# A hybrid attention and expert step on one core: 115 no-operations leave TensorE's queue, and the softmax normalisation of each head moves from ScalarE to VectorE

## The chip, the cores and the metric

The kernel runs on one core of one Trainium2 chip. The metric is device time in microseconds (us) of one execution. Three runs of the kernel before gave 3775.26, 3769.67 and 3772.39 us, median 3772.39.

## The reference, cut to what matters

One layer over 256 context tokens and 1024 latent tokens, width 2048, all in fp32. Each group of tokens goes through a modulated norm, one input projection into eight attention heads (two key/value heads) and four pooling groups, one output projection, and sixteen experts that each choose their tokens.

```
h = modulate(rmsnorm(x, norm_mix), sh1, sc1)
q, k, v, p = split(h @ w_in)
# per head: scores over a local window of up to 3 blocks of 128 and 512 cached keys, plus one sink logit
p_attn = softmax(concat([s_loc, s_ctx, sink]))
attn = p_attn[loc] @ v_local + p_attn[ctx] @ v_cached
mix = concat([attn, pool_mixer(p)]) @ w_out
x = x + g1 * mix
h = modulate(rmsnorm(x, norm_ffn), sh2, sc2)
# expert choice: the top tokens of each expert, silu(xs @ w_gate) * (xs @ w_up) @ w_down, scattered back
x = x + g2 * expert_choice_ffn(h)
y = rmsnorm(x, norm_final)
```

## The kernel before

The program is written engine by engine, each engine with its own instruction stream and explicit semaphores; nothing reorders it. Weights come in pieces of 1 MB by SyncE's queue; ScalarE makes a rounded high part of each (L800, L990) and VectorE the low part (L1061, L1298), and TensorE multiplies three combinations of high and low parts (two in the experts).

Four stretches follow each other. The first, to about 910 us, streams `w_ada` and `w_in` for the modulation rows and the input projection. Then come three token chunks (`CH`, index `tc`): four blocks of 128 latent tokens, four more, and two blocks of context tokens; each chunk does its attention and pooling, then its output projection. The last stretch is a loop over the sixteen experts (L721 on TensorE, `pe.Fori`): one body of instructions in memory, run sixteen times with a branch back at its end. A tail of final norms follows it.

Attention is a list of units. For each block b there is one unit that transposes the queries, eight head units, and one or two units of the pooling mixer. The four engines walk the list in step, with software pipelining. In TensorE's slot k stand the scores of head k (L594, L597), the product with the values of head k-2 (L619), and the transposes of the probabilities of head k-1 (L634). VectorE adds the masks to the scores (L1152, L1155), takes the row maximum (L1156) and makes the exponential's bias of it (L1157), then copies a part of the transposed probabilities of the head before (L1186). ScalarE takes the exponential with the row sum beside it (L902), the exponential of the sink (L905), and copies the other part of the transposed probabilities of the head before (L924). After each fourth head, ScalarE (L929) and VectorE (L1192) also split the attention output into its high and low part. Then VectorE adds the sink to the sum (L1198) and takes the reciprocal (L1199), signals `sum_ok`, and ScalarE scales the probabilities in place (L933) and signals `p_ok`. TensorE's transposes of that head wait for `p_ok`. GpSimd works on the pooling windows (L1517 to L1526) in the same time, and issues the small loads and stores.

The probabilities of a head are 896 numbers wide in each of 128 partitions in most latent blocks (`128x896`), 768 in the first and the last block, and 256 in the context chunk. They lie in a tile `pp` of the arena `arena_cd`, under which name the trace shows them, as it does most tiles of the attention; `sm` holds the small statistics.

TensorE's stream begins with 115 no-operations (L540, L541), each of which only counts a semaphore that nobody waits for. The first real instruction (L544) stands behind them and waits for the constants.

Of the kernel before, what the change touches and what calls it, by code (L numbers as in the profile page):

```python
# [63 lines left out]
NSPL_F = 4  # L64
KF, CF = 8, 256
NADA = 6 * D // CC
PE_PAD = 115
PIECES_E = 2 * (D // P // KF) * (FE // CF) + (FE // P // KF) * (D // CF)


# [94 lines left out]
def hybrid_backbone_step(nc, t, o):  # L165

    ctx = ExitStack()
    with ctx:
        def sem(name):
            return ctx.enter_context(nc.semaphore(name))  # L170
# [179 lines left out]
        ms_ok = sem("ms_ok")  # L350
        h_tr, h_32, h_hi, h_lo = sem("h_tr"), sem("h_32"), sem("h_hi"), sem("h_lo")
        stg_ok, stg_out = sem("stg_ok"), sem("stg_out")
        rtab_in, pe_pad = sem("rtab_in"), sem("pe_pad")
        dve_step, pool_step = sem("dve_step"), sem("pool_step")
        kv_in, q_in, unit_pe = sem("kv_in"), sem("q_in"), sem("unit_pe")
        copied, m_hi, masked, exped, sank = sem("copied"), sem("m_hi"), sem("masked"), sem("exped"), sem("sank")
        sum_ok = sem("sum_ok")
        p_ok, p_tr, pt_a, pt_v, pv_ok, o_hi, o_lo = (sem(n) for n in ("p_ok", "p_tr", "pt_a", "pt_v", "pv_ok", "o_hi", "o_lo"))
        pin_in, mixed = sem("pin_in"), sem("mixed")
        dtab_in, x1_in, dtab_ok = sem("dtab_in"), sem("x1_in"), sem("dtab_ok")  # L360
# [26 lines left out]
        def heads_by(k):  # L387
            return HEADS_BEFORE[k] if k < n_units else n_heads
# [7 lines left out]
        def kind(k):  # L396
            return UNITS[k][1] if 0 <= k < n_units else None

        def in_chunk(k, tc):
            return unit_start[tc] <= k < unit_end[tc]  # L400

        def keys(tc, b):

            loc, ml, mr = local_blocks(tc, b)
            ctx_n = 0 if CH[tc][2] else PAST // P
            return ctx_n, [ctx_n + k for k in loc], ml, mr
# [60 lines left out]
        def _(pe):  # L467
# [69 lines left out]
                last.then_inc(used, 1)  # L537


            for _ in range(PE_PAD):  # L540
                pe.nop().then_inc(pe_pad, 1)  # L541
            pe.wait_ge(consts_in, 16 * N_CONST)
            pe.wait_ge(cond_in, 48)
            nc.tensor.transpose(PS[:, 0, 0:48], cond_r[0:48, :], ident[0:48, 0:48]).then_inc(cond_tr, 1)  # L544
# [245 lines left out]
        def _(act):  # L790
# [99 lines left out]
            for tc, (t0, nt, cond) in enumerate(CH):  # L890
                for k in range(unit_start[tc], unit_end[tc] + 2):
                    if k < unit_end[tc] and kind(k) == "H":
                        _, _, b, h = UNITS[k]
                        hc = heads_by(k)
                        cn, loc, _, _ = keys(tc, b)
                        w = (cn + len(loc)) * P
                        hc_now, w_now = hc, w
                        pair = 2 * (k % 2)
                        act.wait_ge(masked, hc + 1)
                        if hc >= 2:  # L900
                            act.wait_ge(p_tr, hc - 1)
                        nc.scalar.activation(pp[:, hc % 2, 0:w], PS[:, pair:pair + 2, :].rearrange("p a b -> p (a b)")[:, 0:w],  # L902
                                             ACT.Exp, bias=sm[:, hc % 2, 1:2], scale=SCALE,
                                             accum_out=sm[:, hc % 2, 2:3]).then_inc(exped, 1)
                        nc.scalar.activation(sm[:, hc % 2, 3:4], sinks[:, 0, h:h + 1], ACT.Exp,  # L905
                                             bias=sm[:, hc % 2, 1:2]).then_inc(sank, 1)
                    if k < unit_end[tc] and kind(k) == "M":
                        gi = UNITS[k][3]
                        pair = 2 * (k % 2)
                        act.wait_ge(unit_pe, k + 1)  # L910
                        for m in range(2):
                            ct = 2 * gi + m
                            nc.scalar.activation(ahi[:, NH + ct, 0:nt * P], PS[:, pair + m, 0:nt * P], ACT.Copy,
                                                 scale=pscale[:, ct:ct + 1]).then_inc(m_hi, 1)
                    if in_chunk(k - 1, tc) and kind(k - 1) == "H":
                        hc = heads_by(k - 1)
                        cn, loc, _, _ = keys(tc, UNITS[k - 1][2])
                        act.wait_ge(p_tr, hc + 1)
                        if hc >= 2:
                            act.wait_ge(pv_ok, hc - 1)  # L920
                        w = min(4, cn + len(loc))
                        if cn == 0:
                            w = 1
                        nc.scalar.activation(pT[:, hc % 2, 0:w, :], PS[:, 4, 0:w * P].rearrange("p (a b) -> p a b", a=w),  # L924
                                             ACT.Copy).then_inc(pt_a, 1)
                    if in_chunk(k - 2, tc) and kind(k - 2) == "H" and UNITS[k - 2][3] % 4 == 3:
                        _, _, b, h = UNITS[k - 2]
                        act.wait_ge(pv_ok, heads_by(k - 2) + 1)
                        nc.scalar.activation(ahi[:, h - 3:h + 1, b * P:(b + 1) * P],  # L929
                                             PS[:, 6 + h // 4, :].rearrange("p (a b) -> p a b", a=4), ACT.Copy).then_inc(o_hi, 1)  # L930
                    if k < unit_end[tc] and kind(k) == "H":
                        act.wait_ge(sum_ok, hc_now + 1)
                        nc.scalar.activation(pp[:, hc_now % 2, 0:w_now], pp[:, hc_now % 2, 0:w_now], ACT.Copy,  # L933
                                             scale=sm[:, hc_now % 2, 5:6]).then_inc(p_ok, 1)
                if tc == 2:
                    act.wait_ge(aff_tr, 1)
                    act.wait_ge(h2_out, 16 * ST)
                    act.wait_ge(x1_out, 16 * 8)
                    nc.scalar.activation(affT[:, 0:NS], PS[0:NE, 2:4, :].rearrange("p a b -> p (a b)"), ACT.Copy).then_inc(affT_ok, 1)

                def squares(cc):
                    for m in range(nt):
                        act.wait_ge(x1_ok, x1_by(tc, cc) - nt + m + 1)
                        n = 4 * (4 * tc + cc) + m if tc < 2 else 32 + 2 * cc + m
                        if n:
                            act.wait_ge(sq2_ok, n)
                        nc.scalar.activation(junk2, x1[:, m, cc * CC:(cc + 1) * CC], ACT.Square,
                                             accum_out=ss2[:, t0 + m, cc:cc + 1]).then_inc(sq2_ok, 1)

                for cc in range(4):  # L950
                    for kg in range(4):
                        split_hi()
                        if kg == 2 and cc:
                            squares(cc - 1)
                squares(3)
                act.wait_ge(ms2_ok, tc + 1)
                nc.scalar.activation(rs2[:, 1, t0:t0 + nt], rs2[:, 0, t0:t0 + nt], ACT.Sqrt).then_inc(root2_ok, 1)

                def router_exp(i):
                    act.wait_ge(lmax_ok, i + 1)  # L960
                    nc.scalar.activation(aff[:, i, :], PS[:, 6 + i % 2, 0:NE], ACT.Exp, bias=rs2[:, 4, i:i + 1],
                                         accum_out=rs2[:, 5, i:i + 1]).then_inc(lexp_ok, 1)

                for i in range(t0, t0 + nt):
                    for q in range(4):
                        n = 4 * i + q
                        act.wait_ge(h2_tr, n + 1)
                        if n >= 4:
                            act.wait_ge(h2T_used, n - 3)
                        nc.scalar.activation(h2T[:, q], PS[:, q, :].rearrange("p (a b) -> p a b", a=4), ACT.Copy).then_inc(h2T_ok, 1)  # L970
                    if i > t0:
                        router_exp(i - 1)
                router_exp(t0 + nt - 1)
# [73 lines left out]
        def _(dve):  # L1047
# [3 lines left out]
            def link(ins):  # L1051

                steps[0] += 1
                ins.then_inc(dve_step, 1)
                dve.wait_ge(dve_step, steps[0])
# [80 lines left out]

            for tc, (t0, nt, cond) in enumerate(CH):
                for k in range(unit_start[tc], unit_end[tc] + 2):
                    if k < unit_end[tc]:
                        _, kd, b, h = UNITS[k]  # L1140
                        pair = 2 * (k % 2)
# [46 lines left out]
                    if in_chunk(k - 2, tc) and kind(k - 2) == "H" and UNITS[k - 2][3] % 4 == 3:  # L1188
# [2 lines left out]
                        s = (slice(None), slice(h - 3, h + 1), slice(b * P, (b + 1) * P))  # L1191
                        nc.vector.tensor_tensor(alo[s], PS[:, 6 + h // 4, :].rearrange("p (a b) -> p a b", a=4),  # L1192
                                                ahi[s].bitcast(F32), ALU.subtract).then_inc(o_lo, 1)
                    if k < unit_end[tc] and kind(k) == "H":
                        hc = heads_by(k)
                        s = sm[:, hc % 2, :]
                        dve.wait_ge(sank, hc + 1)
                        link(nc.vector.tensor_tensor(s[:, 4:5], s[:, 2:3], s[:, 3:4], ALU.add))  # L1198
                        nc.vector.reciprocal(s[:, 5:6], s[:, 4:5]).then_inc(sum_ok, 1)  # L1199

                def residual(cc):

# [467 lines left out]
```

## Time and profile before

| | before |
|---|---|
| median of 3 runs | 3772.39 us |
| the profiled execution, its own time | 3775.26 us |
| its span, first to last instruction | 3773.5 us |
| TensorE matmul busy | 3384.2 us, 90% |
| TensorE weight loads busy (overlap the matmuls) | 3035.1 us |
| VectorE busy | 2155.4 us, 57% |
| ScalarE busy | 1784.1 us, 47% |
| GpSimd busy | 519.0 us, 14% |

The span is what lies between the first and the last instruction of the profiled execution, and that execution's own time is 1.8 us more. Busy shares are averages over stretches with different limits; a stretch has to be read by itself. In the names of the trace PE is TensorE's matmuls, PEld its weight loads, PEldq and PEq its instruction queue, DVE is VectorE, ACT is ScalarE, POOL is GpSimd and SP is SyncE.

### The profile page before, as it was taken

The page shows a single profiled execution, that of the slowest core. Times are in us where ns is not written, and L with a number is a line of the kernel's source. Part 1 is how long each engine was busy: PE and PEld are TensorE (multiplying, and loading weights), DVE is VectorE, ACT ScalarE, POOL GpSimd, SP SyncE. Part 2 cuts the span into 40 slices and gives each one's busy share as a digit, 9 for nine tenths or more (in the row PEclk, how much of TensorE's full clock was granted, in tenths as well). Part 3 has the DMA queues.
Part 4 walks back from the last instruction along what each step waited for, and adds up shares of the span by engine and source line. Part 5 has one row for each costly group of instructions (what it writes and reads, how often), then busy time and mean ns, then how long its engine had stood idle before and what let it go on. Part 6 is the DMA issues. An engine that isn't in the chain of part 4 may idle for free.

```text
span 3773.5 us, 52003 instructions
## 1 busy us (share of the span) xinstructions
PE 3384.2 (90%) x20875; PEld 3035.1 (80%) x20875; DVE 2155.4 (57%) x2316; ACT 1784.1 (47%) x1933; POOL 519.0 (14%) x581
## 2 busy tenths in 40 slices
PE   5899999997889888997676999999999999999991
PEld 4677777776668776786466999999999999999991
DVE  5634433354653356334594776767667776777664
ACT  5543532453552145323324555555555555555552
POOL 1054045001220023001300000000000000000001
PEclk8899999998999879996787999999999999999996
DMA  7765555586124221532436888888888888888876
GB/s 249 256 220 192 179 182 171 172 281 240 34 87 175 90 82 34 190 112 74 149 130 227 263 258 258 270 274 271 272 270 265 269 265 263 257 263 276 270 242 247
DMA packets 541927, 781.11 MB, mean 207 GB/s; under 512 B 15681, under 2 KB 408945, under 8 KB 529409
## 3 DMA queue, kind: packets, MB, share of 16 engines
q1 hardware_dynamic: 507072, 616.60, 49.9%
q0 software_dynamic: 34752, 163.10, 13.1%
q8 instruction: 70, 1.15, 0.1%
q14 instruction: 33, 0.26, 0.0%
HBM read 713.51 MB, written 66.13 MB: 207 GB/s over the span
## 4 chain that ended last, share of the span: by engine, by line
PE 78%; DVE 9%; ACT 5%; issue 3%; DMA 3%; POOL 2%; ACTq 0%; POOLq 0%; DVEq 0%
PE PS L727 29%; PE PS L535 14%; PE PS L729 12%; PE PS L661 10%; DVE wlo L1061 2%; PE PS L619 2%; PE PS L685 2%; PE PS L482 1%; ACT whi L800 1%; PE PS L483 1%; PE PS L634 1%; PE PS L594 1%; PE PS L604 1%; PE PS L675 1%; DVE lo_f L1298 1%
## 5 line engine op out<-in xcount | busy, mean ns | idle before, releaser
L1298 DVE TENSOR_TENSOR lo_f<-raw_f,hi_f 128x2048 fp32r<-128x2048 f32 x384 | 878.3, 2291 | 390.2 <-ACT hi_f L990 389.6
L727 PE MATMUL PS<-xT,hi_f 128*128 128x320 f32 x4096 | 1055.1, 346 | 0.0
L729 PE MATMUL PS<-xT,lo_f 128*128 128x160 f32 x4096 | 965.9, 236 | 0.0
L1061 DVE TENSOR_TENSOR wlo<-raw,whi 128x2048 fp32r<-128x2048 f32 x204 | 471.6, 2332 | 566.5 <-ACT whi L800 566.0
L729 PEld LDWEIGHTS PS<-xT,lo_f 128*128 128x128 f32 x4096 | 782.3, 191 | 0.0
L727 PEld LDWEIGHTS PS<-xT,hi_f 128*128 128x128 f32 x4096 | 768.8, 188 | 0.0
L990 ACT ACTIVATE hi_f<-raw_f 128x2048 fp32r<-128x2048 f32 x384 | 731.2, 1908 | 72.0 <-PE PS L729 62.9
L800 ACT ACTIVATE whi<-raw 128x2048 fp32r<-128x2048 f32 x204 | 386.6, 1915 | 477.4 <-PE PS L661 195.6
L727 PE MATMUL PS<-hid,hi_f 128*128 128x320 f32 x2048 | 533.6, 346 | 0.0
L729 PE MATMUL PS<-hid,lo_f 128*128 128x160 f32 x2048 | 482.8, 236 | 0.0
L729 PEld LDWEIGHTS PS<-hid,lo_f 128*128 128x128 f32 x2048 | 390.8, 191 | 0.0
L727 PEld LDWEIGHTS PS<-hid,hi_f 128*128 128x128 f32 x2048 | 384.0, 187 | 0.0
L661 PE MATMUL PS<-whi,ahi 128*128 128x512 f32 x640 | 254.9, 398 | 24.3 <-DVE wlo L1061 24.3
L661 PE MATMUL PS<-wlo,ahi 128*128 128x512 f32 x640 | 253.4, 396 | 0.0
L661 PE MATMUL PS<-whi,alo 128*128 128x512 f32 x640 | 253.3, 396 | 0.0
L1600 POOL DMA_INDIRECT resid_s<-y_s,ic_s x16 | 42.9, 2681 | 1398.8 <-DVE y_p L1324 1225.6
L535 PE MATMUL PS<-whi,ahi 128*128 128x512 f32 x480 | 195.6, 408 | 25.7 <-DVE wlo L1061 13.5
L482 PE MATMUL PS<-whi,cond_s 128*128 128x512 f32 x384 | 163.0, 425 | 34.0 <-ACT arena_ab L807 18.7
L535 PE MATMUL PS<-whi,alo 128*128 128x512 f32 x480 | 193.1, 402 | 0.0
L535 PE MATMUL PS<-wlo,ahi 128*128 128x512 f32 x480 | 192.7, 402 | 0.0
L661 PEld LDWEIGHTS PS<-whi,ahi 128*128 128x128 f32 x640 | 123.1, 192 | 53.5 <-DVE wlo L1061 17.5
L1019 ACT ACTIVATE part<-PS 128x320 f32<-128x320 f32 x128 | 56.2, 439 | 219.8 <-PE PS L729 219.8
(243 smaller groups left out, 4699.2 us busy)
## 6 DMA issues: line engine op xcount, KB each, us to landing
raw_f<-w_gate SPq DMA_DIRECT2D x128, 1024.0 KB, 6.5
raw_f<-w_up SPq DMA_DIRECT2D x128, 1024.0 KB, 5.8
raw_f<-w_down SPq DMA_DIRECT2D x128, 1024.0 KB, 5.6
raw<-w_ada SPq DMA_DIRECT2D x96, 1024.0 KB, 5.2
raw<-w_in SPq DMA_DIRECT2D x60, 1024.0 KB, 5.6
raw<-w_out SPq DMA_DIRECT2D x48, 1024.0 KB, 5.1
arena_cd<-mod_rows POOLq DMA_DIRECT2D x9, 1024.0 KB, 7.2
arena_ab<-x_sample POOLq DMA_DIRECT2D x8, 1024.0 KB, 9.7
```

The source lines that it names most:

```text
L482: nc.tensor.matmul(PS[:, 7, :], cond_s[:, kt, :], hi[:, r, :], start=(kt == 0), stop=False)
L535: last = nc.tensor.matmul(out, w, x, start=(kt == 0 and z == 0), stop=(kt == KT - 1 and z == 2))
L619: last = nc.tensor.matmul(PS[:, 6 + h // 4, (h % 4) * P:(h % 4 + 1) * P], vv[:, kb, (h // 4) * P:(h // 4 + 1) * P], pT[:, hc % 2, z, :], s ...
L661: last = nc.tensor.matmul(PS[:, 4 * (cc % 2) + m, :], w, x, start=(kt == 0 and z == 0), stop=(kt == KT - 1 and z == 2))
L685: last = nc.tensor.matmul(PS[:, 6 + i % 2, 0:NE], h2T[:, q, r, :], wr[:, kt, :], start=(kt == 0), stop=(kt == KT - 1))
L727: nc.tensor.matmul(PS[:, b + m, 0:2 * CAP], hi_f[:, n % NSPL_F, r, w], x, start=(kt == 0), stop=False, skip_group_check=True)
L729: ins = nc.tensor.matmul(PS[:, b + m, 0:CAP], lo_f[:, n % NSPL_F, r, w], x[:, 0:CAP], start=False, stop=(kt == last_kt), skip_group_check= ...
L800: nc.scalar.activation(whi[:, n % NSPLIT], raw[:, n % NRAW], ACT.Copy).then_inc(hi_ok, 1)
L990: nc.scalar.activation(hi_f[:, n % NSPL_F], raw_f[:, n % NRAW_F], ACT.Copy).then_inc(f_hi_ok, 1)
L1019: nc.scalar.activation(part[:, c % 2, :].rearrange("p (a b) -> p a b", a=2), PS[:, b:b + 2, CAP:2 * CAP], ACT.Copy).then_inc(part_ok, 1)
L1061: nc.vector.tensor_tensor(wlo[:, n % NSPLIT], raw[:, n % NRAW], whi[:, n % NSPLIT].bitcast(F32), ALU.subtract).then_inc(lo_ok, 1)
L1298: nc.vector.tensor_tensor(lo_f[:, n % NSPL_F], raw_f[:, n % NRAW_F], hi_f[:, n % NSPL_F].bitcast(F32), ALU.subtract).then_inc(f_lo_ok, 1)
```

## The change

The two edits are independent. The first takes away the 115 no-operations at the head of TensorE's stream, and with them nothing else; all later TensorE instructions stand 115 places earlier in memory.

The second moves the scaling of the probabilities. It was a ScalarE `activation` with Copy and a scale, behind a semaphore from VectorE's reciprocal. It is now a VectorE `tensor_scalar` right behind that reciprocal, and `p_ok` comes from VectorE. The block of add, reciprocal and scale is written at the start of unit k+1 where add and reciprocal were at the end of unit k. ScalarE's instruction and the semaphore `sum_ok` go.

```diff
-            for _ in range(PE_PAD):
-                pe.nop().then_inc(pe_pad, 1)
             pe.wait_ge(consts_in, 16 * N_CONST)
...
-                    if k < unit_end[tc] and kind(k) == "H":
-                        act.wait_ge(sum_ok, hc_now + 1)
-                        nc.scalar.activation(pp[:, hc_now % 2, 0:w_now], pp[:, hc_now % 2, 0:w_now], ACT.Copy,
-                                             scale=sm[:, hc_now % 2, 5:6]).then_inc(p_ok, 1)
...
                 for k in range(unit_start[tc], unit_end[tc] + 2):
+                    if in_chunk(k - 1, tc) and kind(k - 1) == "H":
+
+                        hc = heads_by(k - 1)
+                        cn, loc, _, _ = keys(tc, UNITS[k - 1][2])
+                        w = (cn + len(loc)) * P
+                        s = sm[:, hc % 2, :]
+                        dve.wait_ge(sank, hc + 1)
+                        link(nc.vector.tensor_tensor(s[:, 4:5], s[:, 2:3], s[:, 3:4], ALU.add))
+                        link(nc.vector.reciprocal(s[:, 5:6], s[:, 4:5]))
+                        nc.vector.tensor_scalar(pp[:, hc % 2, 0:w], pp[:, hc % 2, 0:w], s[:, 5:6], None,
+                                                ALU.mult).then_inc(p_ok, 1)
...
-                    if k < unit_end[tc] and kind(k) == "H":
-                        hc = heads_by(k)
-                        s = sm[:, hc % 2, :]
-                        dve.wait_ge(sank, hc + 1)
-                        link(nc.vector.tensor_tensor(s[:, 4:5], s[:, 2:3], s[:, 3:4], ALU.add))
-                        nc.vector.reciprocal(s[:, 5:6], s[:, 4:5]).then_inc(sum_ok, 1)
```

The place that matters on VectorE is between two heads of a latent block. Before, the reciprocal of one head (L1199) is followed by the masks of the next:

```order
157 L1198 TENSOR_TENSOR sm<-sm 128x1
158 L1199 RECIPROCAL sm<-sm 128x1
159 L1152 TENSOR_TENSOR PS<-PS,maskL 128x128
160 L1155 TENSOR_TENSOR PS<-PS,maskR 128x128
161 L1156 TENSOR_REDUCE sm<-PS 128x1
162 L1157 TENSOR_SCALAR sm<-sm,sinks 128x1
```

After the change the same place of VectorE's stream, between the same two heads, reads (the lines are numbered anew: L1137 and L1138 are add and reciprocal, L1139 the scaling, L1154 and L1157 the masks, L1158 the maximum, L1159 the bias):

```order
165 L1137 TENSOR_TENSOR sm<-sm 128x1
166 L1138 RECIPROCAL sm<-sm 128x1
167 L1139 TENSOR_SCALAR arena_cd<-arena_cd,sm 128x896
168 L1154 TENSOR_TENSOR PS<-PS,maskL 128x128
169 L1157 TENSOR_TENSOR PS<-PS,maskR 128x128
170 L1158 TENSOR_REDUCE sm<-PS 128x1
171 L1159 TENSOR_SCALAR sm<-sm,sinks 128x1
```

Add and reciprocal keep their neighbours, whatever unit they are written under; the only thing that moves is the 896-wide scaling, which now stands ahead of the next head's masks on VectorE. On TensorE the order of the real instructions is unchanged.

## Rows read from the trace of the kernel before

**Rows 1.** TensorE's start: the no-operations (ns min/median/max), and a piece of the chain of waits.
```profile
L541 PEldq EVENT_SEMAPHORE  x115: 51/51/51, 0.8 to 18.3; - x115
...
14.90 3.63 issue
```

**Rows 2.** Timeline of steady heads, fourth block of chunk 0: start us, us, instruction, [idle].
```profile
1082.36 1.01 ACT L902 ACTIVATE arena_cd<-PS,sm 128x896 f32<-128x896 f32 x1 [2.42 <-DVE sm L1157]
...
1083.87 0.16 DVE L1199 RECIPROCAL sm<-sm 128x1 f32<-128x1 f32 x1
...
1084.44 0.30 DVE L1152 TENSOR_TENSOR PS<-PS,maskL 128x128 f32<-128x128 f32 x1 [0.40 <-PE PS L597]
...
1086.48 1.01 ACT L902 ACTIVATE arena_cd<-PS,sm 128x896 f32<-128x896 f32 x1 [1.37 <-DVE sm L1157]
...
1088.32 0.30 DVE L1152 TENSOR_TENSOR PS<-PS,maskL 128x128 f32<-128x128 f32 x1 [0.17 <-PE PS L597]
...
1090.36 1.01 ACT L902 ACTIVATE arena_cd<-PS,sm 128x896 f32<-128x896 f32 x1 [1.14 <-DVE sm L1157]
```

**Rows 3.** Timeline at the sixth head of the second block of chunk 0.
```profile
1009.06 0.16 DVE L1199 RECIPROCAL sm<-sm 128x1 f32<-128x1 f32 x1
1009.14 0.28 DVE L1152 TENSOR_TENSOR PS<-PS,maskL 128x128 f32<-128x128 f32 x1
```

**Rows 4.** The scaling by its line: durations (ns min/median/max), and who waited for it (us, times).
```profile
L933 ACT ACTIVATE arena_cd<-arena_cd,sm x80: 507/1041/1043, 947.6 to 1828.8; 128x896 f32<-128x896 f32 x48, 128x768 f32<-128x768 f32 x16, 128x256 f32<-128x256 f32 x16
...
  PE PS L634: 45.1, 23
```

**Rows 5.** Groups by line, two windows, 43:48 and 286.5:294: busy us, mean ns, idle.
```profile
L1090 DVE TENSOR_SCALAR arena_ab<-arena_ab,rsx 128x2048 f32<-128x2048 f32 x4 | 4.9, 1284 | 0.0
...
L1090 DVE TENSOR_SCALAR arena_ab<-arena_ab,rsx 128x2048 f32<-128x2048 f32 x4 | 6.8, 1766 | 0.0
```

**Rows 6.** The row maximum and the add of the sink, by their tile (ns min/median/max).
```profile
L1156 DVE TENSOR_REDUCE sm<-PS x80: 404/1091/1093, 944.8 to 1826.9; 128x1 f32<-128x896 f32 x48, 128x1 f32<-128x768 f32 x16, 128x1 f32<-128x256 f32 x16
...
L1198 DVE TENSOR_TENSOR sm<-sm x80: 149/159/1797, 947.2 to 1828.4; 128x1 f32<-128x1 f32 x80
```

**Rows 7.** Timeline at the first head of the third block of chunk 0, with GpSimd.
```profile
1028.04 3.94 POOL L1520 TENSOR_TENSOR arena_cd<-arena_cd 128x1050 f32<-128x1050 f32 x2
...
1030.22 1.04 ACT L933 ACTIVATE arena_cd<-arena_cd,sm 128x896 f32<-128x896 f32 x1 [1.12 <-DVE sm L1199]
...
1031.32 1.76 PE L634 MATMUL PS<-ident,arena_cd 128*128 128x128 f32 x7 [4.07 <-ACT arena_cd L933]
```

**Rows 8.** Busy us of each engine in a window, then PEclk (the granted clock), DMA share, GB/s.
```profile
1028.00:1036.00 8.00, 4.68 (x12) 3.04 (x13) 4.57 (x9) 4.96 (x9) 7.64 (x5) 0.60 0.00 1
```

**Rows 9.** DMA queues (packets, MB, share): whole run; window 2040:2150; the last of window 2150:3650.
```profile
q8 instruction: 70, 1.15, 0.1%
...
q8 instruction: 6, 0.10, 0.4%
...
q14 instruction: 1, 0.01, 0.0%
```

**Rows 10.** Window 2040:2043 of the queues, then two windows as in rows 8.
```profile
q8 instruction: 1, 0.02, 1.9%
...
2028.00:2041.10 13.10, 12.20 (x81) 12.20 (x82) 3.70 (x5) 5.29 (x6) 1.89 (x2) 0.81 0.36 121
...
2134.30:2238.40 104.10, 103.00 (x808) 102.79 (x808) 73.52 (x72) 60.20 (x56) 6.46 (x4) 1.00 0.85 267
```

**Rows 11.** End of a pass of the expert loop: the branch (ns min/median/max), then the timeline.
```profile
L721 PEldq COMPARE_BRANCH  x16: 76/208/234, 2134.6 to 3695.6; - x16
...
3487.37 0.30 PE L739 MATMUL PS<-ident,yT 128*128 128x128 f32 x1 [1.07 <-DVE y_s L1321]
...
3488.19 0.39 PE L727 MATMUL PS<-xT,hi_f 128*128 128x320 f32 x1
```

**Rows 12.** DMA issues: the smallest plain load, KB each, median us from issue to landing.
```profile
arena_ab<-b_ada POOLq DMA_DIRECT2D x24, 2.0 KB, 2.4
```

More of the change, by code:

```diff
@@ L66 @@
 NADA = 6 * D // CC
-PE_PAD = 115
 PIECES_E = 2 * (D // P // KF) * (FE // CF) + (FE // P // KF) * (D // CF)
@@ L352, in hybrid_backbone_step @@
         stg_ok, stg_out = sem("stg_ok"), sem("stg_out")
-        rtab_in, pe_pad = sem("rtab_in"), sem("pe_pad")
+        rtab_in = sem("rtab_in")
         dve_step, pool_step = sem("dve_step"), sem("pool_step")
@@ L356, in hybrid_backbone_step @@
         copied, m_hi, masked, exped, sank = sem("copied"), sem("m_hi"), sem("masked"), sem("exped"), sem("sank")
-        sum_ok = sem("sum_ok")
         p_ok, p_tr, pt_a, pt_v, pv_ok, o_hi, o_lo = (sem(n) for n in ("p_ok", "p_tr", "pt_a", "pt_v", "pv_ok", "o_hi", "o_lo"))
@@ L896, in _ @@
                         w = (cn + len(loc)) * P
-                        hc_now, w_now = hc, w
                         pair = 2 * (k % 2)
```

## The prediction, made before the changed kernel had run

> **What bounds the kernel now.** I read the busy table first (TensorE's matmuls 90% of the span), then the chain of waits, which runs through TensorE in the experts and the projections and alternates with the other engines in the attention. The two edits touch three places, and each was read for itself: the start of TensorE's stream, the attention, and, because instructions move in memory, the expert loop.
>
> At the start the 115 no-operations stand 0.15 us apart, from 0.8 to 18.3 us [rows 1]. The last constants land at 14.90, and the chain holds 3.63 us in which nothing else is waited for [rows 1].
>
> In the attention TensorE is nearly full at steady heads: from exponential to exponential it is 4.12 us and then 3.88 [rows 2], mean 4.0. VectorE is close behind. Before the masks of the next head it idles 0.40 and 0.17 us until TensorE's scores are there [rows 2], mean 0.29. At the sixth head it does not idle at all: the mask starts 0.08 us after the reciprocal's start [rows 3].
>
> In the expert loop a pass takes 104.10 us with 103.00 us of matmuls [rows 10]. Whatever TensorE loses there adds to the time.
>
> **The no-operations, at the start.** The first transpose can go when the constants are there, at about 14.95 instead of 18.5. What follows is a chain of compute on ScalarE, VectorE and TensorE, whose DMAs are issued when a buffer comes free and so move with it: -3.6 us, and between 0 and -3.6 if an early load holds the chain for a while.
>
> **The scaling moves ahead of the masks.** ScalarE loses 80 instructions of 1.04 us or less [rows 4]. What it does next, the exponential of the next head, waits for VectorE's bias, not for ScalarE, so nothing is won by that. VectorE gets 80 instructions that the trace does not show. The nearest rows are those of L1090, the same operation 2048 wide from SBUF to SBUF: 1.284 us alone [rows 5]. With 0.16 us fixed, about the reciprocal's duration [rows 3], the rest scales with the width: 0.16 + 1.12 x 896/2048 = 0.65 us, for 768 wide 0.58, for 256 wide 0.30. From above it is bounded by the row maximum over the same 896 numbers at the ordinary pace, 1.09 us [rows 6]; from below by the width part alone, 0.49. I take 0.65, as it is the same operation.
>
> Behind the scaling, on VectorE, stand the masks, the maximum and the bias of the next head, for which ScalarE waits. The step from reciprocal to mask was 0.08 us [rows 3]. It becomes 0.20 (a dependent step such as the scaling's own start behind the reciprocal, 1083.87 to about 1084.07) plus 0.65, less 0.08 of overlap: +0.69 us, or +0.62 and +0.34 for the narrow ones. At steady heads 0.29 of it lies in the idle time: +0.40 per head. The next limit is then the circle exponential, sink, add, reciprocal, scaling, masks, maximum, bias, exponential, about 4.4 us, above TensorE's 4.0.
>
> A latent block has three to four steady steps (1.3 us) and the sixth head without cover (0.69). The last two heads lie beside the pooling unit's matmuls. That is 2.0 us in each of 8 blocks: 16 us. The context chunk has 16 heads bound by the same circle; about 12 steps of 0.34 count: 4 us.
>
> The first heads of a block are a case of their own. TensorE has nothing to do until the first head's probabilities are scaled: it idles 4.07 us [rows 7]. GpSimd runs its pooling windows then, and the tensor_scalar is slowed by it: four of L1090 beside GpSimd took 6.8 us busy, 1.766 each, against 1.284 [rows 5]. The add L1198, two operands of SBUF, takes 0.159 us in the median and up to 1.797 [rows 6]. If the scaling waits for the GpSimd instruction in flight, it starts not at 1030.22 but at 1028.04 + 3.94 = 1031.98 [rows 7], and ends at 1032.6 instead of 1031.26: +1.4 us. Six of the eight latent blocks have GpSimd at work there. With a little for the second head I take 1.5 us each, 9 us. In the other two the scaling comes 0.4 us earlier than ScalarE's, which I leave out. If the scaling is not blocked, these 9 us become -2.
>
> Beside that: the Trainium skill's page "SBUF — State Buffer", section "Who interferes with whom", says that a tensor_scalar in a two-port mode takes the port pair that VectorE shares with GpSimd for the whole instruction, and that the later one blocks fully. By that rule every scaling issued during a pooling instruction waits for its end, which is the 9 us; by L1090's mean it would be some 0.5 us each and 1 us in all.
>
> Attention: 16 + 4 + 9 = +29 us. With the upper duration about 50, with the lower and no blocking about 15.
>
> **The expert loop moves in memory.** The queue q8 moved 70 pieces, 1.15 MB [rows 9], so 16.4 KB each. TensorE's stream has (20,875 - 15 x 808) x 2 = 17,510 matmul and weight-load instructions (20,875 of each kind in the table, 808 per pass [rows 10]), with queue instructions about 18,000: some 256 per piece. So q8 carries TensorE's instructions, each about once. In the first pass of the loop it moves 6 pieces [rows 9], and in the window 2150:3650, 14 further passes, it has no row at all; only one packet of q14 is there [rows 9]. All the code of the loop stays in the engine.
>
> A pass is 1,616 matmul and load instructions and about 46 others, 1,662 or 6.5 pieces. The first piece border inside it lies about where 2040:2043 has its packet, 81 + 82 instructions and a few others, some 170, after the start [rows 10]. Borders at 170, 426, ... 1450: six, so the pass touches 7 pieces. Taking 115 instructions away ahead of it moves borders to 285, 541, ... 1565, and adds one at 29. That is seven borders and 8 pieces. (TensorE's queue runs a little ahead of the packets' effects; that moves each border by some tens, more likely later.) As the piece after the last is fetched when the last is entered (70 pieces for a stream of about 70.5), nine are in play.
>
> Whether nine fit, the trace does not show; it shows that eight do. If they don't, the first piece of the loop is gone when the branch wants it, and TensorE stands until it is back, 15 times. The price has no row. A small load takes 2.4 us from issue to landing [rows 12], and a q8 piece about 1.2 us (0.4% of 16 engines over 110 us is 7.0 us for 6 [rows 9]): 3.5 us. From that goes the cover, the transposes already queued, 3487.37 to 3488.19, 0.8 us [rows 11], and what the branch takes now, 0.2 [rows 11]: 2.5 us. From below it is near 0, if the fetch is the 1.2 us alone. From above it is 6: two pieces, and a drop of the granted clock. After the 4.07 us idle the clock is at 0.60 over 8 us [rows 8], a mix of its two levels; after the 1.07 us at the pass's end [rows 11] it stays 1.00 [rows 10]. I take 2.5: 15 x 2.5 = +37 us, bounds 0 and +90.
>
> Beside that: the Trainium skill's page "Runtime: NRT & Kernel Launch", section "Instruction fetch mechanics", gives TensorE 128 KiB in blocks of 16 KiB, which is eight, and says that a taken branch to a block that is not held waits for a DMA. By its eight the ninth piece pushes out the first. The same section speaks of a window of two pages; by that the loop would fetch in each pass already, and the trace has no q8 packet from 2150 to 3650 [rows 9], so the trace disagrees there.
>
> **The sum.** The profiled execution took 3775.26 us, 2.9 over the median. On it: -3.6 + 29 + 37 = +62. On the median: 3772.4 + 62.4 = 3835 us.
>
> **The rivals.**
> (a) The loop stays in the engine, because the border falls just before the loop's start or because nine pieces fit. Only attention and start count: 3772.4 + 29 - 3.6 = 3798. For it: the border stands only 29 instructions inside. Against: eight pieces are already full with the one fetched ahead.
> (b) Faster. TensorE waits 45.1 us, 23 times, for the scaling at its transposes [rows 4], and the scaling is 0.4 us shorter on VectorE (1.04 to 0.65). If VectorE's delay of the masks does not come through, because it falls into idle time, 23 x 0.4 = 9 us go, and 3.6 at the start: 3760. It decides where VectorE's idle before the masks is over 0.69 us; rows 2 show 0.40 and 0.17, rows 3 none.
> (c) Nothing that can be seen: (a) with the scaling at 0.49 us, unblocked, and most of it beside TensorE, +4 to +10 in the attention and -3.6: 3776.
> (d) The loop's passes cost more than I take, with a drop of the clock at each: 15 x 6 = 90, 3772.4 - 3.6 + 29 + 90 = 3888.
>
> **Chances and range.** The forecast 0.63, (a) 0.17, (b) 0.05, (c) 0.08, (d) 0.07. Within 0.2% (7.5 us, about what a measurement of this kernel can tell from no change) is (c); faster is (b); the rest, 0.87, is slower. The range reaches down past (a) at 3798 with its lower attention and up to (d): 3786 to 3886. The forecast's own range is 3808 to 3875.
>
> **What would show it.** Start: L544's transpose at about 15 us. Attention: the scaling at 0.65 us on VectorE, up to 2 beside GpSimd; no idle before the masks; exponentials 4.4 us apart instead of 4.0; chunk 0's attention 11 to 13 us longer. Loop: q8 with 8 or 9 packets in each pass, 190 or more in all instead of 70, a pass of 106 to 107 us, and L727's first matmul late by the difference; if q8 stays at 70, the loop's step is wrong and the time is near (a). If exponentials stay 4.0 us apart, the attention's step is wrong.

## The result: 3.5% slower, and the profile after

The changed kernel took 3903.97 us in the median of four runs (3896.87 to 3906.58), the kernel before 3771.03 (3766.34 to 3775.26). The ratio is 1.035, with a 95% interval of 1.0332 to 1.0368: 133 us slower. Forecast were 3835 us, 62 more than before, in a range up to 3886. The sign and the two places that lose were right, the size was not. The execution that the profile shows took 3897.14 us by its own time, 7 less than the median.

The page of the changed kernel, its busy table and its instruction queue (compare the table before and [rows 9]):

```profile
span 3895.4 us, 51888 instructions
PE 3418.8 (88%) x20875; PEld 3064.1 (79%) x20875; DVE 2206.0 (57%) x2396; ACT 1715.3 (44%) x1853; POOL 528.4 (14%) x581
...
q8 instruction: 205, 3.36, 0.4%
```

ScalarE gave up 80 instructions and 69 us, VectorE took 80 and 51 us. That alone says little. The line of q8 says much: 205 packets instead of 70, that is 15 x 9 more, nine for each pass of the expert loop but the first.

TensorE's branch at the loop's end by its line (ns min/median/max; compare [rows 11]); the q8 line of the queues in the window 3593:3700, one pass; and the timeline around one branch:

```profile
L717 PEldq COMPARE_BRANCH  x16: 79/5276/5707, 2143.0 to 3817.4; - x16
...
q8 instruction: 9, 0.15, 0.6%
...
3593.71 0.30 PE L735 MATMUL PS<-ident,yT 128*128 128x128 f32 x1 [1.08 <-DVE y_s L1317]
3599.56 0.63 PE L723 MATMUL PS<-xT,hi_f 128*128 128x320 f32 x1 [4.79 <-issue]
```

The branch took 0.21 us in the median and takes 5.28 now. The first matmul of the next pass comes 5.85 us after the last outputs' transposes begin, where it was 0.82 [rows 11]; for 4.79 us TensorE has nothing to do, and the releaser is "issue", no engine and no data. Two windows, the 6 us behind that idle time and the whole pass before it, show the rest (columns as in [rows 8]):

```profile
3598.00:3604.00 6.00, 4.44 (x19) 4.45 (x19) 0.55 (x3) 0.00 (x0) 3.49 (x2) 0.51 0.77 198
3481.90:3593.70 111.80, 105.23 (x812) 104.57 (x811) 74.92 (x75) 61.33 (x58) 8.10 (x4) 0.97 0.80 251
```

Each pass begins at a granted clock of 0.51, the lower level of 1.2 GHz, where it was 1.00 [rows 10]. That lasts 6.8 us in most passes, 10 to 14 in some. The matmuls of the pass in the second row are busy 105.23 us instead of 103.00. From branch to branch a pass takes 111.61 us in the median; it was 104.07. Fifteen passes at 7.54 us more are 113 us, most of the loss.

The attention's three chunks, each from its first transposes to its output projection, first before, then after (columns as in [rows 8]):

```profile
934.20:1117.60 183.40, 156.19 (x858) 112.93 (x858) 109.45 (x241) 100.97 (x179) 51.13 (x46) 0.91 0.12 37
1349.40:1537.40 188.00, 158.66 (x860) 115.90 (x860) 112.67 (x247) 101.65 (x181) 53.70 (x51) 0.90 0.12 34
1768.40:1856.80 88.40, 45.11 (x190) 32.64 (x190) 33.88 (x103) 34.12 (x98) 35.87 (x53) 0.73 0.19 59
```

```profile
910.20:1107.00 196.80, 159.33 (x858) 115.01 (x858) 132.57 (x273) 69.82 (x147) 52.13 (x46) 0.92 0.11 34
1339.80:1537.40 197.60, 159.98 (x860) 115.12 (x860) 134.46 (x279) 70.29 (x149) 54.58 (x51) 0.91 0.11 33
1769.20:1862.00 92.80, 47.53 (x190) 35.22 (x190) 39.15 (x119) 25.86 (x82) 35.86 (x53) 0.72 0.17 53
```

They grew by 13.4, 9.6 and 4.4 us. Between two heads of the changed kernel, the fourth block of chunk 0, at the place of [rows 2]:

```profile
1074.47 1.01 ACT L897 ACTIVATE arena_cd<-PS,sm 128x896 f32<-128x896 f32 x1 [2.58 <-DVE sm L1159]
...
1075.98 0.17 DVE L1138 RECIPROCAL sm<-sm 128x1 f32<-128x1 f32 x1
1076.18 0.69 DVE L1139 TENSOR_SCALAR arena_cd<-arena_cd,sm 128x896 f32<-128x896 f32 x1
...
1076.78 0.29 DVE L1154 TENSOR_TENSOR PS<-PS,maskL 128x128 f32<-128x128 f32 x1
...
1078.82 1.01 ACT L897 ACTIVATE arena_cd<-PS,sm 128x896 f32<-128x896 f32 x1 [2.58 <-DVE sm L1159]
```

The scaling takes 0.69 us. The mask stands 0.80 us behind the reciprocal's start instead of 0.08 [rows 3], with no idle time ahead of it. From exponential to exponential it is 4.35 us, where it was 4.12 and 3.88 [rows 2].

One thing does not fit the edits: the stretch ahead of chunk 0 ended 24 us sooner in this execution (910.2 against 934.2 us), of which the start would explain 3.7 (the first transpose ran at 14.8 instead of 18.5 us).

### The profile page after: what moved, and what is told of

It is laid out like the page before. It is cut to its first block, busy times and chain, and to the rows that moved or that the text cites. A ratio compares the mean times of both kernels' runs of the same rounds, so it can differ in the third digit from the quotient of the medians.

```text
span 3895.4 us, 51888 instructions
## 1 busy us (share of the span) xinstructions
PE 3418.8 (88%) x20875; PEld 3064.1 (79%) x20875; DVE 2206.0 (57%) x2396; ACT 1715.3 (44%) x1853; POOL 528.4 (14%) x581
## 4 chain that ended last, share of the span: by engine, by line
PE 74%; DVE 10%; ACT 5%; issue 4%; DMA 4%; POOL 3%; DVEq 0%; ACTq 0%; POOLq 0%
PE PS L723 29%; PE PS L533 12%; PE PS L725 11%; PE PS L657 9%; PE PS L615 2%; DVE wlo L1052 2%; DVE lo_f L1294 2%; PE PS L681 2%; ACT whi L796 1%; PE PS L630 1%; PE PS L600 1%; PE PS L671 1%; PE PS L480 1%; PE PS L481 1%; DMA arena_ab<-k_rope 1%
## 5 line engine op out<-in xcount | busy, mean ns | idle before, releaser
L723 PE MATMUL PS<-xT,hi_f 128*128 128x320 f32 x4096 | 1093.4, 354 | 71.4 <-issue 39.6
L725 PE MATMUL PS<-xT,lo_f 128*128 128x160 f32 x4096 | 981.8, 240 | 0.0
L723 PEld LDWEIGHTS PS<-xT,hi_f 128*128 128x128 f32 x4096 | 792.8, 194 | 75.6 <-issue 75.4
L725 PEld LDWEIGHTS PS<-xT,lo_f 128*128 128x128 f32 x4096 | 806.1, 197 | 0.0
L480 PE MATMUL PS<-whi,cond_s 128*128 128x512 f32 x384 | 160.3, 417 | 27.4 <-DVE wlo L1052 14.7
L897 ACT ACTIVATE arena_cd<-PS,sm 128x896 f32<-128x896 f32 (+2 forms) x80 | 70.4, 880 | 254.6 <-DVE sm L1159 254.6
```

The source lines that it names most:

```text
L480: nc.tensor.matmul(PS[:, 7, :], cond_s[:, kt, :], hi[:, r, :], start=(kt == 0), stop=False)
L723: nc.tensor.matmul(PS[:, b + m, 0:2 * CAP], hi_f[:, n % NSPL_F, r, w], x, start=(kt == 0), stop=False, skip_group_check=True)
L725: ins = nc.tensor.matmul(PS[:, b + m, 0:CAP], lo_f[:, n % NSPL_F, r, w], x[:, 0:CAP], start=False, stop=(kt == last_kt), skip_group_check= ...
```

## The experiments

Theory P: the no-operations matter by the place they give the expert loop in memory. Without them the loop touches eight pieces of instructions instead of seven, the piece fetched beyond its end pushes out its first, and TensorE waits for that at every branch. Theory D: VectorE's scaling stands in a circle of waits between one exponential and the next. Their rivals are named in the expectations.

**e1, the no-operations removed, the scaling left on ScalarE.**

```diff
-            for _ in range(PE_PAD):
-                pe.nop().then_inc(pe_pad, 1)
```

> The kernel before, without the 115 no-operations; the scaling stays on ScalarE. Theory P (the place in memory costs the loop): 205 q8 packets, a branch of about 5.3 us, a pass of 111.6 us instead of 104.07, so +112 us in the loop; less 3.7 us at the start, and less whatever the first stretch gained beyond that in the changed kernel (24 us ahead at chunk 0's first transposes). Time 3771 + 112 - 4 to - 24 = 3859 to 3879. Rival S (the loop's cost comes with the scaling's move): loop unchanged, 70 q8 packets, 3747 to 3767. If the 20 us of the first stretch belong to the start edit they show here again; if they are chance of that execution, they don't.

Measured: 3878.89 us, ratio 1.0308 (1.0286 to 1.033), against 3767.01 for the kernel before: +112 us. Its queue and its branch:

```profile
q8 instruction: 205, 3.36, 0.4%
L719 PEldq COMPARE_BRANCH  x16: 79/5229/5662, 2124.1 to 3798.3; - x16
```

A pass took 111.59 us. The loop's loss belongs to this edit alone, and S falls. Chunk 0's first transposes came at 922 us, halfway between the 910 and the 934 of the first two traces.

**e2, the no-operations back at the head, the scaling on VectorE.**

```diff
+            for _ in range(115):
+                pe.nop().then_inc(pe_pad, 1)
             pe.wait_ge(consts_in, 16 * N_CONST)
```

(against the changed kernel)

> The changed kernel with the 115 no-operations put back at the head of TensorE's stream: the scaling's move alone. Theory P: 70 q8 packets, pass 104.07 us; attention as in the changed kernel, exponentials 4.35 us apart, +23 us over the two latent chunks, +4 in the context chunk and +4 to +5 behind it: 3771 + 28 to 33 = 3799 to 3804. Rival S: the loop slow here too, 3900. Rival N (attention's loss is paid back elsewhere): 3771 within 5.

Measured: 3795.76 us, ratio 1.0092 (1.0069 to 1.0115): +29 us. 70 packets of q8, a pass of 104.07 us, 4.34 us from exponential to exponential. From chunk 0's first transposes to the last exponential of chunk 1 it was 612.3 us; before it was 589.3. The median is 3 us below the expected band.

**e3, the kernel before, its no-operations moved to where chunk 0 begins.**

```diff
-            for _ in range(PE_PAD):
-                pe.nop().then_inc(pe_pad, 1)
...
                 if tc == 0:
+                    for _ in range(115):
+                        pe.nop().then_inc(pe_pad, 1)
                     pe.wait_ge(stg_ok, staged_by(15))
```

> The kernel before with the 115 no-operations moved from the head of TensorE's stream to where chunk 0 begins; TensorE is idle there for 27 us (907 to 934.2) and 115 x 0.151 = 17.4 us fit in. Theory P: the loop stands at the same place in memory as before, so 70 q8 packets and 104.07 us a pass; the start gains 3.7 us: 3767, or about 3747 if the first stretch's further gain is of the start edit. Rival (the no-operations help by something they do at the start): slow loop, 3860 to 3880.

Measured: 3768.88 us, ratio 1.0011 (0.9997 to 1.0026). 70 packets, 104.07 us a pass: it is the count ahead of the loop that matters, not what stands at the start. The first transpose runs at 14.9 instead of 18.5 us, and yet nothing is gained. But this run doesn't price the start by itself. The expectation took 27 us of idle time at chunk 0; the idle time just before its first transposes is 13.02 us, and the 115 no-operations, from 910.2 to 927.9 us, do not fit into it. The timeline there, the kernel before and then e3:

```profile
934.20 2.15 PE L581 MATMUL PS<-ident,arena_cd 128*128 128x128 f32 x9 [13.02 <-DMA arena_cd<-qkv_rows]
...
928.11 3.69 PE L581 MATMUL PS<-ident,arena_cd 128*128 128x128 f32 x18 [16.04 <-issue]
```

The data no longer ends the wait, the no-operations do, and some 3 us of idle time come on top. That is about what the start was to gain.

**e4, the changed kernel with the no-operations at that place.**

> The changed kernel with 115 no-operations where chunk 0 begins. Theory P: loop as before (104.07 us a pass, 70 q8 packets), attention as changed: run e3 plus 28 to 33 us, 3776 to 3800. It is the pair of e3 for the scaling, as e2 is of the kernel before; both differences should agree within 5 us. Rival: the two edits work on each other, and the differences disagree.

Measured: 3798.71 us, ratio 1.0086 (1.0053 to 1.0118): 29.8 us over e3, as e2 is 28.8 over the kernel before. The two edits don't work on each other there.

**e5 and e6, other counts.** e5 has 243 = 115 + 128 no-operations ahead of the loop (90 at the start, 153 at chunk 0), e6 has 371 = 115 + 256 (90, 165, and 116 at TensorE's wait for the first gathered tokens).

```diff
+            for _ in range(90):
+                pe.nop().then_inc(pe_pad, 1)
             pe.wait_ge(consts_in, 16 * N_CONST)
...
                 if tc == 0:
+                    for _ in range(153):
+                        pe.nop().then_inc(pe_pad, 1)
                     pe.wait_ge(stg_ok, staged_by(15))
```

> The kernel before with 243 = 115 + 128 no-operations ahead of the expert loop (90 at the start, 153 where chunk 0 begins), half a piece of 256 instructions further on. Theory P (only the loop's place relative to the pieces counts): its first border lies some 170 to 190 - 128 = 40 to 60 instructions inside, 8 pieces, so 205 q8 packets, a pass of about 111.6 us, 3870 to 3885. Rival Q (no-operations ahead are what helps, and more of them do no harm): 70 packets, 104.07 us, 3760 to 3775.

> The kernel before with 371 = 115 + 256 no-operations ahead of the loop (90 at the start, 165 where chunk 0 begins, 116 where TensorE waits for the first gathered tokens). Theory P: one whole piece further, so the same place relative to the borders as before: 70 or 71 q8 packets, 104.07 us a pass, 3760 to 3780. Rival Q says the same here; a rival by which the distance from the program's start or the total length decides says slow, 3870 or more.

One execution each: 3884.55 us and 3786.1 us. The queue and the branch of e5, then of e6:

```profile
q8 instruction: 206, 3.38, 0.4%
L723 PEldq COMPARE_BRANCH  x16: 79/5192/5444, 2138.1 to 3804.6; - x16
```

```profile
q8 instruction: 71, 1.16, 0.1%
L725 PEldq COMPARE_BRANCH  x16: 76/208/234, 2146.0 to 3706.9; - x16
```

Half a piece more is as bad as none; a whole piece more, and the loop is as fast as before, with one packet more in all. Q falls. e6 is 6 us over its band, with the loop at 104.07. Its no-operations explain that: the 165 at chunk 0 last from 912.7 to 937.8 us, and TensorE idles 23.5 us there instead of 13.0; the 116 at the first gathered tokens make the idle time there 19.12 us, where it was 15.35.

**e7, the idle time alone.** No piece is missed; 36 no-operations stand at the top of each pass.

```diff
             with pe.Fori(0, NE) as e:
+                for _ in range(36):
+                    pe.nop().then_inc(pe_pad, 1)
```

(and 80 at chunk 0 instead of 115 at the start)

> No piece is missed here, but TensorE is made to idle: 36 no-operations (36 x 0.151 = 5.4 us) at the top of each pass of the expert loop, and 80 instead of 115 ahead of it, so that the longer pass still touches 7 pieces. It prices the second half of the loss by itself. Theory C (the idle time also lowers the granted clock for 6.8 us, which costs some 3 us): PE idles about 4.5 us, the clock falls to half for one or two stretches, a pass is 104.07 + 4.6 + 3 = 111.6 us, 70 q8 packets. Rival: the low clock belongs to the fetch and not to the idle time: pass 108.6 to 109 us with the clock at 1.00.

One execution: 3890.9 us, 70 packets, the branch at 0.208 us, a pass of 112.13 us. The timeline at one pass's start, and the 5 us behind it:

```profile
2475.26 0.63 PE L729 MATMUL PS<-xT,hi_f 128*128 128x320 f32 x1 [5.02 <-issue]
...
2475.00:2480.00 5.00, 4.74 (x19) 4.75 (x20) 0.00 (x0) 0.00 (x0) 1.94 (x2) 0.50 0.95 261
```

The clock falls without any fetch. 112.13 - 104.07 = 8.06 us, of which 5.02 are idle and 3.0 are the matmuls at the lower level. In the changed kernel the same split reads 4.7 idle (4.42 to 5.07) and 2.8. The second part of a pass's loss is the clock's answer to the idle time.

**e8, half of the scaling.** Against e2, `0:w // 2` in place of `0:w`; the other half of each head's probabilities is left unscaled.

> Run e2 (115 no-operations at the head, scaling on VectorE) with only the first half of each head's probabilities scaled; the other half is left unscaled. Theory D (the scaling stands in the circle through exponential, reciprocal, masks and maximum): 0.69 us becomes 0.45, and the step from exponential to exponential at steady heads goes from 4.35 to 4.11 us; the latent chunks from chunk 0's first transposes lose about 14 us against the kernel before instead of 23; time 3784 to 3790. Rival G (the loss is only at the first heads, where the scaling waits for GpSimd): the step stays 4.35 and the time that of e2, 3796.

Measured: 3783.52 us, ratio 1.0051 (1.0034 to 1.0067). The scaling by its line, and three exponentials:

```profile
L1141 DVE TENSOR_SCALAR arena_cd<-arena_cd,sm x80: 285/453/2002, 938.3 to 1836.0; 128x448 f32<-128x448 f32 x48, 128x384 f32<-128x384 f32 x16, 128x128 f32<-128x128 f32 x16
...
990.46 1.01 ACT L899 ACTIVATE arena_cd<-PS,sm 128x896 f32<-128x896 f32 x1 [2.34 <-DVE sm L1161]
994.58 1.01 ACT L899 ACTIVATE arena_cd<-PS,sm 128x896 f32<-128x896 f32 x1 [2.35 <-DVE sm L1161]
998.69 1.01 ACT L899 ACTIVATE arena_cd<-PS,sm 128x896 f32<-128x896 f32 x1 [2.34 <-DVE sm L1161]
```

0.23 us less scaling, 0.23 us less from exponential to exponential (4.34 to 4.11). So the scaling lies in the circle with its full length, theory D. The latent chunks lost 11 us against the kernel before instead of 23; I had expected 14, and the time is half a microsecond below the band. G falls for the steady heads.

**e9, e10, e11, where the borders lie.** As e3, with 64, 24 and 150 no-operations.

> The kernel before with 64 no-operations, where chunk 0 begins, instead of 115 at the head. Theory P: the first border lies 51 instructions further inside the loop than before, at about 220 to 240, still under 256, and the last one well ahead of the end: 7 pieces, 70 q8 packets, 104.07 us a pass, 3755 to 3778. A rival by which just the one place fits says 111.6 us a pass and 3870 to 3885.

> The same with 24. Theory P: the first border moves 91 further in, to 260 to 280, so the one before it, at 5 to 25, comes inside: 8 pieces, 205 q8 packets, a branch of 5.2 us, 111.6 us a pass, 3870 to 3885. If it is fast, the borders lie earlier than the packets' times let me think, by 20 instructions or more.

> The same with 150. Theory P: the first border moves 35 towards the loop's start, to 135 to 155; the seventh border inside would stand 1,536 later, at 1,671 to 1,691, behind the pass's 1,662 instructions: 7 pieces, fast, 70 q8 packets, 3755 to 3778. If it is slow, with 205 packets, the borders lie earlier by 10 instructions or more, and e10 should then be fast.

One execution each: 3768.99, 3913.59 and 3773.29 us; 70, 205 and 70 packets; passes of 104.07, 113.98 and 104.07 us. So every count tried from 64 to 150 is good, and 0, 24 and 243 are bad. e10 is worse than expected by 2.4 us a pass. Its timeline says why (start, idle):

```profile
2239.74 0.63 PE L727 MATMUL PS<-xT,hi_f 128*128 128x320 f32 x1 [4.58 <-DVE lo_f L1298]
2244.86 0.43 PE L727 MATMUL PS<-xT,hi_f 128*128 128x320 f32 x1 [1.95 <-issue]
```

About 3 us after the first matmul TensorE stands again, for 0.9 to 3.3 us in the fifteen passes. Before that second wait 12 matmuls and 13 weight loads run, so the border lies some 25 to 30 instructions behind the loop's start, and the second piece is wanted before it has come: its packet starts 6.9 to 10.0 us after the branch. (The row puts the first wait down to VectorE's `lo_f`; the branch of 5.3 us just ahead of it is the cause, as VectorE waited for TensorE.)

## Why the prediction was wrong, by its own steps

**The start, -3.6 us: not borne out, and not settled.** The transpose moved to 14.8 us as said. e3 is at 1.0011 (0.9997 to 1.0026), but it pays about 3 us for its no-operations at chunk 0, so it can't tell 3.6 us at the start from nothing. What the traces show is that the lead shrinks at once: VectorE's fifth piece of weights starts at 33.2 to 34.2 us in the ten executions with none or 90 of the no-operations at the head, and at 35.7 to 35.8 in the three with 115; the hundredth starts between 620 and 634 us in both kinds. Which wait takes it I have not isolated. The traces show that the stretch's length scatters by itself: chunk 0 began at 910 to 938 us over thirteen executions, with the granted clock at its lower level for 61 to 92 us up to 890 us. The least, 61, belongs to the trace that began at 910, and the one that began at 934 had 92. The 24 us by which the first trace of the changed kernel led at chunk 0 are inside that scatter. That what follows "moves with it" was argued from a chain of one execution; a gain of 3.6 us is smaller than what the stretch does by itself.

**The scaling's duration, 0.65 us: 0.69 measured.** For 768 wide 0.62 (0.58), for 256 wide 0.35 (0.30). The nearest row, of the same operation, was a good guide.

**The circle, about 4.4 us from exponential to exponential: 4.35.** Chunks 0 and 1 lost 23 us, chunk 2 4.4. Attention was to cost 29 us; e2 gives 28.8 and e4 29.8 over e3. The total is closer than its terms. From exponential to exponential, before and after, the step behind the sixth head grew by 0.72 us in the mean (0.69 was taken) and the context chunk by 4.0 us (4), but the three steady steps of a block by 0.7 us together, where 1.3 was taken. The step ahead of the last head, put at nothing, grew by 0.5 us, and as much came back before the next block.

**GpSimd blocks the scaling at first heads, 1.4 us: right.** Timeline of the changed kernel, first head of the third block, for [rows 7]:

```profile
1010.29 3.94 POOL L1516 TENSOR_TENSOR arena_cd<-arena_cd 128x1050 f32<-128x1050 f32 x2
...
1012.47 2.24 DVE L1139 TENSOR_SCALAR arena_cd<-arena_cd,sm 128x896 f32<-128x896 f32 x1
...
1014.76 1.76 PE L630 MATMUL PS<-ident,arena_cd 128*128 128x128 f32 x7 [5.33 <-DVE arena_cd L1139]
```

Here the scaling takes 2.24 us instead of 0.69. GpSimd's instruction ends at 1014.23, and 0.48 us later the scaling is done. TensorE idles 5.33 us instead of 4.07: +1.3. That is what the Trainium skill's page "SBUF — State Buffer", section "Who interferes with whom", says of a `tensor_scalar` in a two-port mode: the later one blocks fully. The trace agrees with that rule, and not with the 0.5 us that L1090's mean would have given. In the first two heads of the six blocks the scaling took 1.5 to 2.2 us eight times. It did not cost the full sum of these: from the second to the third head it was 4.9 to 5.9 us in five of the six blocks, where it had been 6.01. The first two steps of the six blocks together cost 8.9 us more than before; 9 were taken.

**Eight pieces and the ninth that pushes out the first: right.** Seven borders, 9 packets in each pass, 205 where "190 or more" was written. e5, e6, e9, e10 and e11 place the borders within the bounds worked out from the packets' times. Seven pieces and the one ahead stay (e3, e9, e11), eight and the one ahead don't (e1, e5, e10); that it is the ninth that takes the first one's place fits the counts of 9 packets a pass, but no row shows which piece a packet holds. e10's second wait puts the first border some 25 to 30 instructions inside the loop; 91 no-operations and one whole piece from there, the kernel before has it at about 190 rather than 170, and the changed kernel at about 50 rather than 29. The Trainium skill's page "Runtime: NRT & Kernel Launch", section "Instruction fetch mechanics", gives TensorE 128 KiB in blocks of 16 KiB, which is eight, and the trace agrees; its window of two pages is contradicted by every run with 70 packets.

**The price of a branch, 2.5 us: this is the step that failed.** It was 7.5, and 15 x 5 = 75 us is the error, more than the whole 70 by which the sum was short. Two terms were mis-sized. The fetch was taken as a small load's 2.4 us plus a packet's 1.2, less a cover of 1.0. Measured, the branch takes 5.28. In the trace the missing piece's packet starts 2.6 to 3.2 us after the branch begins and takes 1.1; another 1.5 pass until the branch is done. So a packet's start is as late as a whole small load, and what follows its end has no counterpart in a load. The cover by transposes still queued, taken as 0.8, was 0.4: a branch 5.07 us longer left 4.7 us of idle time (4.42 to 5.07). So the wait itself is 4.7 us and not 2.5. The second term is the clock. I had it only in the upper bound: after 1.07 us of idle time the clock stayed [rows 10, 11], after 4.07 it was low [rows 8]; with 2.5 us in mind I took it to stay. At 4.7 it falls in every pass and costs 2.8 us. So 2.2 of the missing 5 us are the fetch and 2.8 the clock. The two are not independent, and a range for one of them must carry the other: after 4.07 us of idle time rows 8 already showed the lower level. The upper bound of 6 us a pass was too low for the same reason.

What stays open: e1 and e2 add up to +141 us, and the changed kernel measured +133. The ratios' product is 1.040 against 1.035. In the changed kernel's own trace the loop and the three chunks also lost 113.5 + 27.4 = 141 us, while its first stretch was 24 us shorter; so the first stretch's scatter may hold the difference, which I did not test.

## What to carry to other kernels

A loop whose body nearly fills what an engine keeps of its instructions (here 6.5 pieces, where 7 and the one ahead stay) is fast or slow by where it begins. Read the instruction queue in the trace: no packets in the later passes is what you want, and after any edit ahead of such a loop on its engine, even of instructions that do nothing, read it again. Instructions put there as filling are free only as far as the engine waits anyway. Before moving work to a less busy engine, ask what stands behind it in that engine's order; the share of busy time (VectorE 57%) said nothing about the circle of waits, the idle time ahead of the next instruction (0.17 and 0.40 us) said how much of the move would be free. And a stall on TensorE is to be priced with what the clock does after it.

## What the runs showed of the hardware that I had not expected

- A branch of TensorE to instructions no longer held takes 5.2 to 5.4 us in the median (the changed kernel, e1, e5, e10), against 0.21 when they are there; the packet itself takes 1.1 of it. With the drop of the clock that follows, 7.5 us a pass.
- If the missing piece is left again after some 25 instructions, a second wait of 0.9 to 3.3 us begins about 3 us after the pass's first matmul (e10).
- 4.4 to 5.1 us without a matmul lower the granted clock to 0.5 for 6.8 us or more, in all 15 passes of the changed kernel, whether the cause is a fetch or no-operations (e7). That costs about 3 us.
- A no-operation that counts a semaphore takes TensorE's queue 0.15 us, 115 of them 17.4 us. Where TensorE waits 13 us for chunk 0's data anyway, 64 fit in (e9: 13.5 us of idle time); 115 make it 16.0 us (e3) and 150 make it 22.2 us (e11).
